# Attention scores issued in pairs on opposite row halves, two attentions of one mixer in one stream, and one mixer's weight rests moved from GpSimd to VectorE

## The diff under test

In mixer 0 and mixer 1 the units are ordered so that two neighbours lie on rows 0 to 63 and 64 to 127, and the products of both are issued alternately, into two banks (`pe_scores`). To that end heads are permuted in the weights. In mixer 1 the groups of D and C alternate in one stream, beginning with D; TensorE no longer waits for VectorE before the first scores, and before the first turn it makes six products that nobody reads (`pe_fill`). Mixer 0's nine rests are made by VectorE, between its scale and rotate steps.

```diff
-        def pool_rest(g, S, n):
+        def vec_rest(v, S, i):
             at = plan[S["name"]]
...
+            v.wait_ge(hi_made, at["split"] + i + 1)
+            if i >= 2:
+                v.wait_ge(split_used, at["split"] + i)
+            slot = (at["chunk"] + i) % WEIGHT_SLOTS
+            v.eng.tensor_tensor(S["lo"][i % 2][:, :], ring[:, slot, :], S["hi"][:, i % 2, :].bitcast(F32),
+                                ALU.subtract).then_inc(used[slot], 1)
...
             if split in (FFN, FFN_SIDE):
                 v.seen[hi_made] = v.job["split"]
                 vec_lo(v, split["ahead"], 0)
+            elif split:
+                vec_rest(v, split, 0)
             j = v.take("V")
...
             for i in range(len(items) + 1):
                 if i < len(items):
                     scale(i)
+                if split and i % 2 == 0:
+                    vec_rest(v, split, i // 2 + 1)
                 if i and items[i - 1]["rot"]:
                     rotate(i - 1)
+                if split and i == len(items):
+                    vec_rest(v, split, 8)
...
+        def pe_fill(pe, n):
+            j = pe.job["A"]
+            pe.wait_ge(freed["A"][j % 4], pe.opens(j))
+            for _ in range(n):
+                pe.eng.matmul(banks["A"][j % 4][:, 0:TC], cat["ident"], const[:, 0:TC], start=True, stop=True)
+
+        def pe_scores(pe, units):
+            for m in range(len(units[0]["maps"])):
+                jobs = [pe.take("V") for _ in units]
+                for j in jobs:
+                    pe.wait_ge(freed["V"][j % 4], pe.opens(j))
+                last = len(units[0]["maps"][m]) - 1
+                for i in range(last + 1):
+                    for un, j in zip(units, jobs):
+                        q, k = un["maps"][m][i]
+                        ins = pe.eng.matmul(banks["V"][j % 4][:, 0:un["nk"]], q, k, start=i == 0, stop=i == last)
+                        if i == last:
+                            ins.then_inc(full["V"][j % 4], 1)
...
-                if u is not None:
-                    for parts in us[u][2]["maps"]:
...
+                if u is not None and us[u][2]["scores"]:
+                    pe_scores(pe, [us[u + i][2] for i in range(us[u][2]["scores"])])
+                if st["turned"] == 0 and fill:
+                    pe_fill(pe, fill)
...
-        def att1(which):
+        def att1():
             gs = []
             for t in range(4):
...
+                for which in (1, 0):
+                    units = []
                     for qt in range(2):
                         q = slice(P * qt, P * qt + P)
...
+                        for i, o in enumerate(BOTH):
+                            h = 2 * t + i
+                            ro = slice(64 * i + 32 * (t % 2), 64 * i + 32 * (t % 2) + 32)
+                            one = {"nk": TC, "sink": None, "slot": 2 * i + qt, "scores": 2 - 2 * i}
...
-            pe.wait_ge(v_pe, pe.next(v_pe))
-            pe_att(pe, att1(0), W1)
-            pe_att(pe, att1(1), W1)
+            pe.next(v_pe)
+            pe_att(pe, att1(), W1, fill=6)
...
-            vec_heads(v, rope_items0(), two(rt0), in0, ro0)
+            vec_heads(v, rope_items0(), two(rt0), in0, ro0, SPLIT0)
...
-            pool_rest(g, SPLIT0, 9)
```

More of the change, by code:

```diff
@@ L237, in build @@
         x_made, h_made = sem("x_tiles_made"), sem("h_tile_made")
-        side_read = sem("side_modulation_read")
         head_summed = sem("index_head_summed")
@@ L778, in act_heads_step, with vec_heads @@
                 act_root(act, norm[i - 1], rt[(i - 1) % 2][:, 0:it["n"]], it["over"], par("eps"))
-        def vec_heads(v, items, rt, inv_t, rot_t):
+        def vec_heads(v, items, rt, inv_t, rot_t, split=None):
             v.stage()
@@ L865, in flat, with pe_att @@
             return [(g, qi, un) for g, grp in enumerate(gs) for qi, un in enumerate(grp["units"])]
-        def pe_att(pe, gs, W, side=0):
+        def pe_fill(pe, n):
[15 more added lines that the diff above has]
+                            ins.then_inc(full["V"][j % 4], 1)
+        def pe_att(pe, gs, W, side=0, fill=0):
             pe.stage()
@@ L946, in act_att @@
                     act.wait_ge(full["A"][j % 4], act.fills(j))
-                    act.eng.activation(W["pT"][:, g % 2, 0:nc_, qi * P:(qi + 1) * P],
+                    act.eng.activation(W["pT"][:, g % 2, 0:nc_, un["slot"] * P:(un["slot"] + 1) * P],
                                        banks["A"][j % 4][:, 0:nc_ * P].rearrange("p (c q) -> p c q", c=nc_),
@@ L1040, in build @@
         yT = hT
+        BOTH = [slice(0, 64), slice(64, P)]
         def rope_items0():
@@ L1055, in att0 @@
                 for t in range(4):
[L1056 to L1059, removed]
+                    units = []
+                    for qt in range(2):
+                        for i, r in enumerate(BOTH):
                             q0 = T * side + P * qt
-                            units.append({"maps": [[(fm0[r, AQ + h % 4, q0:q0 + P], fm0[r, AK, k0:k0 + nk])]], "nk": nk,
-                                          "scale": 0.125, "sink": par("sink", h),
+                            units.append({"maps": [[(fm0[r, AQ + t, q0:q0 + P], fm0[r, AK, k0:k0 + nk])]], "nk": nk,
+                                          "scale": 0.125, "sink": par("sink", t + 4 * i), "slot": 2 * i + qt, "scores": 2 - 2 * i,
                                           "mask": cat["amask"][:, qt * T:(qt + 1) * T] if side == 0 else None})
-                        heads.append((slice(64 * (h % 2), 64 * (h % 2) + 64), [vt0[:, kt, r] for kt in kts]))
-                    gs.append({"units": units, "heads": heads, "dst": yT[:, t, T * side:T * side + T]})
+                    gs.append({"units": units, "heads": [(r, [vt0[:, kt, r] for kt in kts]) for r in BOTH],
+                               "dst": yT[:, t, T * side:T * side + T]})
                 for h in range(4):
@@ L1071, in att0 @@
                                 for m in range(2)]
-                        units.append({"maps": maps, "nk": nk, "scale": 0.125, "sink": None, "mask": None})
+                        units.append({"maps": maps, "nk": nk, "scale": 0.125, "sink": None, "mask": None, "slot": qt, "scores": 1})
                     gs.append({"units": units, "dst": yT[:, 4 + h, T * side:T * side + T],
@@ L1119, in items1b @@
             return its
-        def att1(which):
+        def att1():
             gs = []
             for t in range(4):
-                units, heads = [], []
-                for h in (2 * t, 2 * t + 1):
-                    o = slice(64 * (h % 2), 64 * (h % 2) + 64)
+                for which in (1, 0):
+                    units = []
                     for qt in range(2):
                         q = slice(P * qt, P * qt + P)
[L1129 to L1137, removed]
+                        for i, o in enumerate(BOTH):
+                            h = 2 * t + i
+                            ro = slice(64 * i + 32 * (t % 2), 64 * i + 32 * (t % 2) + 32)
+                            one = {"nk": TC, "sink": None, "slot": 2 * i + qt, "scores": 2 - 2 * i}
+                            if which == 0:
+                                one.update({"maps": [[(qn1[o, t, q], kn1[o, t, :]), (qr1[ro, t // 2, q], fm1[ro, KR, :])]],
+                                            "scale": 96 ** -0.5, "mask": None})
+                            else:
+                                one.update({"maps": [[(fm1[o, DQ + t, q], fm1[o, DK + t, :])]], "scale": 0.125,
+                                            "mask": bias1[:, 2 * h + qt, :]})
+                            units.append(one)
+                    values = vt1 if which else vm1
+                    gs.append({"units": units, "dst": ym1[:, 4 * which + t, :],
+                               "heads": [(o, [values[:, kt, 128 * t + 64 * i:128 * t + 64 * i + 64] for kt in range(4)])
+                                         for i, o in enumerate(BOTH)]})
             return gs
@@ L1452, in act_mix1 @@
             act.wait_ge(v_a, act.next(v_a, 2))
-            act_att(act, att1(0), W1)
-            act_att(act, att1(1), W1)
+            act_att(act, att1(), W1)
         def vec_mix1(v):
@@ L1458, in vec_mix1 @@
             vec_heads(v, items1b(), two(rt1), in1, ro1)
-            vec_att(v, att1(0), W1)
             v.eng.wait_ge(s_bias, 16)
-            vec_att(v, att1(1), W1)
+            vec_att(v, att1(), W1)
             vec_out(v, T, 5)
@@ L1476, in att2 @@
                 units = [{"maps": [[(qlat[:, h, P * qt:P * qt + P], fs[:, SC, :])]], "nk": T, "scale": 1.0, "sink": None,
-                          "mask": acc[:, qt, :]} for qt in range(2)]
+                          "mask": acc[:, qt, :], "slot": qt, "scores": 1} for qt in range(2)]
                 gs.append({"units": units, "dst": olat[:, h, :], "heads": [(slice(0, P), [ctok[:, kt, :] for kt in range(2)])]})
@@ L2135, in _ @@
             vec_mods(v, 0, side_mods, MOD_FIRST, N_MOD)
-            eng.sem_inc(side_read, 1)
```

(7 more changed lines are left out.)

## The computation

```python
# mixer 0: windowed attention with sinks (8 query heads, 2 key heads) and differential attention (4 heads)
aq, bq, ak, av, bk, bv = split_cols(h @ w_in, AB_SPLITS)
aq, ak = rope(rms_norm(aq)), rope(rms_norm(ak))
y_a = windowed_sink_attention(aq, ak, av, ak_c, av_c, a_sink)
y_b = diff_attend(bq, k_all, v_all, lam)        # softmax(q1 k1) - lam * softmax(q2 k2)
y = concat([y_a, y_b]) @ w_out
# mixer 1: "C", latent attention (8 heads, 64 plain + 32 rotary features) and "D", neighbourhood attention (8 heads)
q = mla_queries(cq, ...); kn, kr, v = mla_keys_values(ckv, ...)
y_mla = mla_attend(q, kn_all, kr_all, v_all)    # softmax((q_n k_n + q_r k_r) * 96**-0.5) v
y_nat = neighbourhood_attention(dq, dk, dv, dk_c, dv_c, d_rpb)
y = concat([y_mla, y_nat]) @ w_out
```

## Baseline

| what | value |
|---|---|
| time, median of 3 runs | 3630.92 us (3627.92 to 3634.61) |
| profiled execution, its span | 3630.09 us, 3628.3 us |
| busy: PE / weight load / DVE / ACT / POOL | 92% / 75% / 45% / 34% / 2% |
| mixer 0: projection, attention (chain of waits) | about 516 to 654 us, 654 to 804 us |
| mixer 1: attention (chain of waits) | 1817.5 to 1953.0 us |
| GpSimd's rest of one chunk in mixer 0 (L345), mean | 4624 ns |
| the same subtraction on VectorE elsewhere (L400), mean | 2292 ns |
| VectorE's scaling of a head tile (L793), 520 to 655 us, mean of 13 | 2030 ns |

### One profiled run, no edit

The page is one execution under the profiler, slowest core; times in us unless marked ns, Lnnn a source line. Parts: engine busy times, 40 slices in busy tenths (PEclk is TensorE's granted clock), DMA queues, the critical chain, the costliest instruction groups (busy, mean ns, idle before and its releaser), DMA issues.

```text
span 3628.3 us, 50776 instructions
## 1 busy us (share of the span) xinstructions
PE 3330.2 (92%) x20584; PEld 2721.0 (75%) x20584; DVE 1642.3 (45%) x2229; ACT 1232.4 (34%) x1822; POOL 61.5 (2%) x25
## 2 busy tenths in 40 slices
PE   5999989998999899999998999999679999996898
PEld 2787757554888678885635998987569999874798
DVE  2232348663333433333534555524745555247354
ACT  3222233553222332223223444422234444132343
POOL 0000012000000000000000000000000000000000
PEclk8999989999999999999968999999799999997999
DMA  6433411562222222222202444533025444320343
GB/s 272 174 128 139 174 59 59 198 232 81 93 93 96 79 93 93 96 90 96 90 0 94 174 175 152 184 117 105 2 90 178 174 162 175 119 79 1 116 175 115
DMA packets 60536, 437.19 MB, mean 120 GB/s; under 512 B 6608, under 2 KB 7888, under 8 KB 8016
## 3 DMA queue, kind: packets, MB, share of 16 engines
q1 hardware_dynamic: 59216, 424.70, 32.2%
q10 hardware_dynamic: 864, 5.80, 0.4%
q0 software_dynamic: 288, 4.29, 0.3%
HBM read 433.72 MB, written 1.05 MB: 120 GB/s over the span
## 4 chain that ended last, share of the span: by engine, by line
PE 84%; DVE 9%; ACT 4%; issue 2%; DMA 1%; DVEq 0%; ACTq 0%; SPq 0%
PE bankA L522 27%; PE bankV L522 27%; PE bankA L455 13%; PE bankV L455 4%; PE bankV L878 3%; PE bankA L369 2%; PE bankA L901 2%; DVE arena L789 2%; PE bankA L890 1%; ACT arena L317 1%; DVE arena L417 1%; DMA ring<-in_stream 1%; PE bankV L1558 1%; DVE arena L793 1%; ACT h_hi L324 1%
## 5 line engine op out<-in xcount | busy, mean ns | idle before, releaser
L400 DVE TENSOR_TENSOR w_lo<-ring,w_hi 128x2048 fp32r<-128x2048 f32 x264 | 605.2, 2292 | 882.1 <-ACT w_hi L394 876.1
L394 ACT ACTIVATE w_hi<-ring 128x2048 fp32r<-128x2048 f32 x264 | 503.8, 1908 | 502.4 <-PE bankA L522 416.0
L522 PE MATMUL bankA<-h_hi,w_lo 128*128 128x256 f32 (+2 forms) x1408 | 472.2, 335 | 55.9 <-DVE h_lo L434 54.0
L522 PE MATMUL bankA<-h_lo,w_hi 128*128 128x256 f32 (+2 forms) x1408 | 462.5, 329 | 0.0
L522 PE MATMUL bankA<-h_hi,w_hi 128*128 128x256 f32 (+2 forms) x1408 | 462.2, 328 | 0.0
L522 PE MATMUL bankV<-h_hi,w_lo 128*128 128x256 f32 (+2 forms) x1408 | 456.2, 324 | 1.6 <-DVE w_lo L400 1.6
L522 PE MATMUL bankV<-h_hi,w_hi 128*128 128x256 f32 (+2 forms) x1408 | 454.3, 323 | 0.0
L522 PE MATMUL bankV<-h_lo,w_hi 128*128 128x256 f32 (+2 forms) x1408 | 454.3, 323 | 0.0
L455 PE MATMUL bankA<-hT,ring 128*128 128x256 f32 (+2 forms) x1296 | 340.3, 425 | 27.2 <-DVEq L2020 13.9
L522 PEld LDWEIGHTS bankA<-h_hi,w_lo 128*128 128x128 f32 (+1 forms) x1408 | 272.6, 194 | 101.1 <-issue 55.4
L455 PEld LDWEIGHTS bankA<-hT,ring 128*128 128x128 f32 (+1 forms) x1296 | 254.5, 198 | 110.3 <-issue 55.0
(11 more groups left out here) (259 smaller groups left out, 4650.7 us busy)
## 6 DMA issues: line engine op xcount, KB each, us to landing
ring<-in_stream SPq DMA_DIRECT2D x404, 1024.0 KB, 4.8
shared<-in_tab POOLq DMA_DIRECT2D x1, 2144.0 KB, 11.3
xT<-in_xT ACTq DMA_DIRECT2D x1, 2048.0 KB, 21.4
arena<-in_bias POOLq DMA_DIRECT2D x1, 2048.0 KB, 8.6
pk<-in_pack ACTq DMA_DIRECT2D x1, 1617.0 KB, 8.1
shared<-in_tab ACTq DMA_DIRECT2D x1, 1280.0 KB, 23.8
out<-hT SPq DMA_DIRECT2D x1, 1024.0 KB, 4.5
const<-in_const ACTq DMA_DIRECT2D x1, 449.0 KB, 11.3
```

The costliest lines, as they stand in the source:

```text
L394: act.eng.activation(w_hi[:, sp % 2, :], ring[:, c % WEIGHT_SLOTS, :], ACT.Copy).then_inc(hi_made, 1)
L400: v.eng.tensor_tensor(w_lo[:, sp % 2, :], ring[:, c % WEIGHT_SLOTS, :], w_hi[:, sp % 2, :].bitcast(F32), ALU.subtract).then_inc(used[c % W ...
L522: ins = pe.eng.matmul(out, l[wc], r, start=start and q == 0, stop=stop and q == 2)
```

## Expected

The prediction took TensorE to bound mixer 1's attention and, at first, mixer 0's, with VectorE close behind there. It summed 3631 - 45 - 6 + 1 = 3580 us, range 3558 to 3607.

## Timing with the edit

The edit hardly moved the run time (+0.33%).

The kernel takes 3635.47 us (median of 20 runs, 3621.4 to 3646.21) against 3626.15 us of the kernel before (20 runs). The ratio is 1.0033, with a 95% interval of 1.0022 to 1.0045: about 0.3% slower. The profiled execution spans 3636.7 us.

The account below looks back on a forecast made before the run.

Parts of the forecast that it names:

- mixer 1's attention: Mixer 1's attention, bound by TensorE: halved score time and a higher clock take 135.5 us to about 90, saving 45.
- the move of the rests: Mixer 0's nine rests, made by VectorE at 2.29 us each: about even, counted as plus 1 us in the sum.
- The two ends: Mixer 0's rests: the first, ahead of the norm's reciprocal, costs 1 us; the last makes TensorE wait, costing 3 us.
- The middle: Mixer 0's rests between the first and the last: they win 3 us.
- the worst case: Mixer 1's clock stays at half, winning only some 15 us; mixer 0's nine rests cost 21 us; ends near 3637 us.
- The scale without GpSimd beside it: VectorE's scaling in the tiles that GpSimd slowed falls from about 3.5 to 0.76 us.
- A pair of scores: Attention scores on TensorE: two halves into two banks cost no more than one, so a pair halves the score time.
- the clock was to come up for most of the stretch: Mixer 1's attention: denser rows should raise TensorE's clock for most of it, as for mixer 0's paired units.
- Mixer 0's attention: Mixer 0's attention: sixteen pairs save 8 and 4 us of TensorE's time; about half is given back, 6 us stay.

## Review

### Why the prediction was wrong

The main cause of the measured outcome: mixer 0's nine weight rests (what is left of a weight chunk beside its leading part; TensorE's products need both) were moved from GpSimd to VectorE, into a place behind the scale of a head tile. With the rests put back on GpSimd alone the kernel took 3593.82 us instead of 3635.47 us; with the rests moved and nothing else changed it took 3667.07 us against 3622.75 us; and with all of the change, but the rests on VectorE ahead of the scale, it took 3586.22 us. The input projection of mixer 0 was 138.1, 179.2 and 131.5 us long in these three, 137.8 us before and 178.9 us after.

Forecast was 3580 us, from 45 us won in mixer 1's attention, 6 us won in mixer 0's, and the move of the rests at about even (1 us lost). From 3631 us these terms add up to 3581 us, not 3580.

- **The move of the rests, forecast 1 us lost, was 41 us lost. This is the step that failed.** Its words were: "the first rest now stands ahead of the norm's reciprocal (plus 1), the last makes TensorE wait (plus 3), the middle wins 3". The two ends held: the long run of products starts 21.9 us after the end of the norm's products before (516.4 - 494.5) and 23.0 us after (515.7 - 492.6), and TensorE waited 2.7 us for the last rest. The middle did not: TensorE waited 30.6 us for the seven rests between. The forecast counted VectorE's work, 2.29 us for a rest against some 2.7 us that the scale gives back. That work was sized well: with the rests ahead of the scale, two tiles with a rest took 15.4 us, where the kernel before took 15.9 us. What it left out is when the rest may begin. A rest behind the scale begins only after TensorE's whole previous tile, ScalarE's copy, square and root, the reciprocal and the scale; and TensorE needs it for the last eight of a tile's 24 products. Work that ran side by side was put in a row, and the period of two tiles became 20.8 us. TensorE waited 33.4 us for rests, and VectorE 54.0 us for ScalarE's roots. The clock fell with the waits: TensorE's busy time for the same products rose from 129.0 to 145.3 us, so some 16 of the 41 us are the same work at a lower granted clock (0.98 before, 0.87 after) and some 25 us are added idle time.
- **The price of the worst case was too low as well.** The strongest way to a slower kernel was to cost nine rests of 2.29 us, 21 us in all. A rest in a closed loop costs more than its own length: per two tiles 2.3 us for the rest, 3.8 us for the eight products behind it and 1.6 us for the sum of squares, less the 2.7 us that the scale gained. That this case ended near 3637 us, close to the measured 3635.47 us, is luck: it took 15 us won in mixer 1 and 21 us lost by the rests, and 24 and 41 us were measured.
- **The scale without GpSimd beside it** was forecast to fall from about 3.5 to 0.76 us; it did (3.43 and 0.76 us in the chains).
- **A pair of scores, issued on opposite row halves into two banks, costs no more than one half**: right, four matmul records in 1.13 us where two took 1.12 us.
- **Mixer 1's attention, forecast 45 us won, won 24** (135.6 to 111.4 us). The halved score time held, and the size was too large, in two places. (A unit is one head and 128 queries; C units are those of the latent attention; a turn is the transposes of a unit's probabilities.) First, the clock was to come up for most of the stretch, and it did for about half, by its average of 0.77 between 0.50 and 1.00. The first 20 us had 0.58; before, the average was 0.66. The reason given, that denser rows bring it up as in mixer 0's paired units, had little under it: in the kernel before, mixer 0's unpaired units ran at 1.00 as well (654 to 703 us). Second, TensorE and VectorE did not overlap as the forecast assumed, which set 60 us of TensorE's work at full clock beside 68 us of VectorE's. TensorE takes its work in the order of the code, and a turn stands behind the next pair's scores: at half clock the chain goes pair's scores 4.0 us, VectorE's maximum 0.70 and normalisation 0.50 us, turn 1.1 us, with the steps between them 7.0 us for two C units. In the kernel with the rests ahead of the scale, at a granted clock of 0.93, eight units still took 24.1 us (1860.89 to 1884.97 us), where the forecast counted 17 us of VectorE's work. TensorE was busy for 16.8 us of these and VectorE for 14.4 us. An estimate from this: at that pace 32 units take 96 us, so the waits between the two kept the stretch above the forecast's 90 us even with the clock nearly up. How the missing 21 us divide between clock and order in the change itself was not settled, nor how the 24 us won divide between the pairs and the one stream. Twelve products that nobody reads ahead of the first turn, instead of six, gave 107.8 us, within the scatter of equal code.
- **Mixer 0's attention, forecast 6 us won, won nothing** (151.3 and 150.8 us). TensorE's busy time there fell from 141.25 to 131.74 us, but it had ceased to set the pace. In the first part the chain is VectorE's steps, one unit every 2.85 us, as it was from 660.82 to 672.21 us in the kernel before already. In the last part the chain passes through the 8.13 us transfer of a weight chunk, with the DMA engines 96% busy (800.8 to 809.0 us); TensorE itself waited 0.28 us for it. All the kernels with pairs have such a transfer in this part of their chain (8.1 to 9.4 us), and those without pairs have none. All of what was won there was given back; the forecast gave back half.

In the kernel before, mixer 1's chain at half clock went from one C unit's scores (4.00 us) to a turn (1.04 us) and straight on to the next scores. In the kernel after it goes (start us, duration us, what):

```profile
1864.19 4.02 PE bankV L886 x7
1868.23 0.70 DVE arena L1004
1869.46 0.50 DVE arena L1030
1870.15 1.09 PE bankA L909 x4
1871.23 4.02 PE bankV L886 x7
```

Two units' scores now take the 4 us that one unit's took, but the turn waits for VectorE behind them, which it did not before.

### What to carry to other kernels

Before moving work to another engine, ask not only whether that engine has room but what stands ahead of the new place in its order, and walk once around: if the consumer makes, further up, what the new place waits for, the move closes a loop and everything on it is added up. Here the same nine subtractions cost 42 us behind the scale (3635.47 us against 3593.82 us with them on GpSimd), and ahead of it they made the stage 6.6 us shorter than GpSimd did. And when an engine's time is cut, look for the second limit in the same stretch before counting the gain.

### What the runs showed of the hardware

VectorE's operations with two SBUF inputs were stretched beside GpSimd's subtraction, 0.76 to about 3.5 us for the scale and 0.70 to 3.71 us for the norm's product, while its reciprocal, 1.5 us of it beside the subtraction, stayed at 3.4 us. A stretched scale ended about 0.55 us after the subtraction did (551.95 against 551.39 us in the kernel before). This fits the Trainium skill, "SBUF — State Buffer", section "SBUF: two separate sides": VectorE and GpSimd share one pair of SBUF ports, which one of them holds for a whole instruction, and a VectorE operation with two SBUF inputs needs it when GpSimd reads SBUF.

Waits of a few us came with a lower clock. In the projection the granted clock fell from 0.98 to 0.87 with the rests behind the scale, and was 0.98 again with the same rests ahead of it; the products with a rest took 502 ns on average instead of 411 ns. After TensorE had stood idle for 4.36 us, the eight products behind a rest took 3.78 us at a clock of 0.50, the level of 1.2 GHz (534.5 to 538.3 us in the kernel after); the same eight of the next tile, which waited for nothing, took 1.98 us at 1.00, the level of 2.4 GHz (544.3 to 546.2 us). In mixer 1 the products that nobody reads ran at a clock of 1.00, and after 5 us without products the next 15 us of paired scores and turns ran at 0.50 in these windows of the kernel after:

```profile
1852.40:1857.90 5.50, 5.39 (x14) 2.17 (x12) 5.10 (x5) 0.00 (x0) 0.00 (x0) 1.00 0.00 0
1857.90:1863.00 5.10, 0.00 (x0) 0.00 (x0) 4.42 (x10) 3.73 (x7) 0.00 (x0) 0.82 0.00 0
1863.00:1878.00 15.00, 13.10 (x36) 5.59 (x36) 7.41 (x19) 5.54 (x12) 0.00 (x0) 0.50 0.01 1
```
